# Folding a pooling branch's channel map into its projection weights, in a two-layer encoder on eight cores

**Profiler page.** One profiled execution on the slowest core, in us unless ns is written; L12 is line 12 of the kernel. 1 busy time (PEld: TensorE's weight loads), 2 busy tenths in 40 slices (PEclk: granted clock), 3 DMA queues, 4 the chain that ended last, 5 costly groups with the idle time before them and its releaser, 6 DMA issues.

```text
span 2208.5 us, 36917 instructions; the slowest of 8 cores (2173.4 to 2208.5 us)
## 1 busy us (share of the span) xinstructions
PE 1979.4 (90%) x13015; PEld 1063.0 (48%) x13144; DVE 1258.1 (57%) x1417; ACT 830.5 (38%) x1411; POOL 658.8 (30%) x435
## 2 busy tenths in 40 slices
PE   4788798978698999999979988899979799999997
PEld 2344354434555555554634434454454465565563
DVE  2355488969466344344545546889956544344355
ACT  3455555646332111111535565555642211111144
POOL 1055377757320000000003535777752000000000
PEclk9899899989799999999999998999979899999999
DMA  9144489997890330340244536989879033033012
GB/s 207 36 74 80 87 136 165 155 123 137 178 177 1 58 58 1 58 77 1 77 116 72 81 59 115 159 150 166 160 152 219 5 58 47 12 58 43 15 49 105
DMA packets 390290, 205.81 MB, mean 93 GB/s; under 512 B 300128, under 2 KB 368864, under 8 KB 390112
## 3 DMA queue, kind: packets, MB, share of 16 engines
q1 hardware_dynamic: 339696, 127.84, 28.4%
q0 software_dynamic: 50416, 75.60, 22.6%
HBM read 182.85 MB, written 23.10 MB: 93 GB/s over the span
## 4 chain that ended last, share of the span: by engine, by line
PE 73%; DMA 7%; DVE 7%; issue 6%; ACT 4%; SPq 2%; POOL 1%; DVEq 0%; ACTq 0%; POOLq 0%; another core or an unknown queue 0%
PE psb L631 27%; PE psb L646 14%; PE psb L416 5%; PE psb L404 5%; DVE X L993 4%; PE psb L527 3%; PE psb L548 3%; PE psb L497 3%; PE psb L615 3%; PE psb L470 3%; PE psb L534 2%; DMA X<-xT 2%; SPq L1278 2%; DMA MIX<-w_ffn_out 2%; PE psb L557 1%
## 5 line engine op out<-in xcount | busy, mean ns | idle before, releaser
L993 DVE TENSOR_TENSOR_SCAN X<-X,psb 128x656 f32<-128x656 f32 (+16 forms) x264 | 619.3, 2374 | 171.5 <-ACT X L804 171.3
L631 PE MATMUL psb<-H,MIX 128*128 128x512 bf16 (+3 forms) x3476 | 623.5, 338 | 10.7 <-DMA MIX<-w_ffn_out 8.4
L1148 POOL TENSOR_TENSOR X<-X 128x272 bf16<-128x272 f32 (+16 forms) x198 | 389.2, 1969 | 346.0 <-DVE X L993 243.0
L631 PEld LDWEIGHTS psb<-H,MIX 128*128 128x128 bf16 x3520 | 345.5, 98 | 277.0 <-issue 9.6
L868 ACT ACTIVATE FB<-psb 128x384 f32<-128x384 f32 (+3 forms) x220 | 112.3, 513 | 695.4 <-PE psb L631 673.6
L1034 DVE TENSOR_TENSOR MIX<-FB,psb 128x384 bf16<-128x384 f32 (+3 forms) x220 | 127.9, 582 | 421.5 <-PE psb L631 413.7
L646 PE MATMUL psb<-MIX 128*128 128x384 bf16 (+3 forms) x1748 | 316.2, 339 | 12.9 <-DVE MIX L1034 12.3
L804 ACT ACTIVATE X<-psb 128x800 f32<-128x800 f32 (+10 forms) x356 | 289.9, 833 | 88.9 <-PE psb L470 45.2
L1046 DVE TENSOR_TENSOR X<-X,psb 128x384 f32<-128x384 f32 (+3 forms) x480 | 273.4, 582 | 49.9 <-PE psb L646 32.2
L646 PEld LDWEIGHTS psb<-MIX 128*128 128x128 bf16 x1760 | 173.1, 98 | 148.5 <-issue 14.0
L1178 POOL DMA_DIRECT2D MIX<-w_ffn_in x24 | 21.3, 889 | 669.2 <-PE psb L646 662.4
(11 more groups left out here) (104 smaller groups left out, 1548.2 us busy)
## 6 DMA issues: line engine op xcount, KB each, us to landing
WB<-w_gates POOLq DMA_DIRECT2D x32, 768.0 KB, 8.2
MIX<-w_ffn_in POOLq DMA_DIRECT2D x20, 1024.0 KB, 15.6
MIX<-w_ffn_out POOLq DMA_DIRECT2D x10, 1024.0 KB, 21.8
X<-xT SPq DMA_DIRECT2D x4, 2048.0 KB, 32.3
X<-xT SPq DMA_DIRECT2D x4, 1536.0 KB, 24.8
WB<-w_in POOLq DMA_DIRECT2D x4, 1024.0 KB, 26.1
MIX<-w_in POOLq DMA_DIRECT2D x4, 1024.0 KB, 27.4
WB<-w_out POOLq DMA_DIRECT2D x4, 1024.0 KB, 13.1
```

The lines of the kernel that those rows point to most:

```text
L631: ins = e.matmul(PS(b[gu], 0, t1 - t0), lhsT=MIX[:, o_:o_ + 128], rhs=H(kc, t0, t1), start=kc == 0, stop=kc == 7)
L993: e.tensor_tensor_scan(out=left, data0=left, data1=PS(7, 0, 1, 0, nq).to_broadcast([nq, n]), initial=1.0, op0=ALU.mult, op1=ALU.add).then_ ...
L1148: e.tensor_tensor(out=weights(u, hh, nq)[:, 0:n], in0=stick(u, nq)[:, hh, 0:n], in1=stick(u, nq)[:, hh, 1:n + 1], op=ALU.subtract).then_in ...
```

**Starting point.**

| what | value |
|---|---|
| measured time, median of 3 (lowest to highest) | 2354.94 us (2207.07 to 2514.96) |
| profiled execution: its time, its span | 2210.04 us, 2208.5 us |
| spans of the 8 cores, granted TensorE clock | 2173.4 to 2208.5 us, 0.956 to 0.964 |
| busy over the span: TensorE, VectorE, ScalarE, GpSimd | 90%, 57%, 38%, 30% |
| 200 to 300 us: TensorE busy, granted clock; VectorE, ScalarE busy | 82.06 us, 0.88; 54.09, 60.36 us |
| 1250 to 1345 us: granted clock | 0.94 |
| TensorE idle before u, band and mix (L416, L431, L435, L453) until an eviction of u, band or mix (L770, L779, L785), both layers | 6.1 + 4.9 + 4.2 + 3.7 + 2.6 + 0.4 + 0.3 = 22.2 us |
| mix matmuls (L453), median of one | x40, 337 ns |
| eight 512-column matmuls of L416 in a row | 1.89 us |
| copies L779, evictions L785 of 512 columns | 589 ns, 692 ns |
| TensorE's wait for the k weights of layer 1 (L404), up to 1153.0 us | 11.7 us |
| first attention scores of layer 0 (L470) | at 97.9 us |

**Computes.**

```python
h = rms_norm(x, norm1_g)
q, k, v, u, gate_pre = split(h @ w_in, ...)        # u: 512 channels, 4 groups of 128
# pool_mixer, group g with window w = 2, 4, 8, 16:
cur = cs[t];  lag = cs[t - w]                      # cs: cumulative sum of u over time
diff = (cur - lag) / min(t + 1, w) - u             # trailing mean minus the token
a = (diff @ mix[g]) * scale                        # 128 x 128 map of each group
merged = g_pool * (a @ w_branch_pool) + g_sb * (s @ w_branch_sb)
x = x + merged @ w_out
```

**Patch.** The host passes the pooling columns of the input weights transposed (512 x 1024). On the chip 32 matmuls per layer (8 groups of 4, each 128 x 128 by 128) multiply them by the channel maps, and 8 copies put the product where the plain weights lay before. In layer 0 this happens among the q projections of tile 3, just ahead of attention, in layer 1 between the q and k projections of tile 0, with the load put ahead of those of k and v. The mix step and its copy are gone; the band result is evicted once, with the scale. The neighbour's band matmul now takes the 16 tokens and writes the 16 columns that can be other than zero (contraction rows 128 to 16, columns 128 to 16; for block 1 only the columns change). u has eight places in place of six, and the plan makes the u blocks of the next tile between the bands of this one.

```diff
@@ laid_out
+        early += [(1.73, ('u', kb, None)) for kb in tile_kbs(0)]
         for i in range(5):
-            early += [(1.73, ('u', kb, None)) for kb in tile_kbs(i)]
-            t = 0.5 * share(i)
-            early += [(t, ('band', i, 0)), (t, ('band', i, 1)), (t / 2, ('mix', i, 0)), (t, ('band', i, 2)),
-                      (t / 2, ('mix', i, 1)), (t, ('band', i, 3)), (t / 2, ('mix', i, 2)), (t / 2, ('mix', i, 3))]
+            ahead = [(1.73, ('u', kb, None)) for kb in (tile_kbs(i + 1) if i < 4 else [])]
+            for g in range(4):
+                if g < len(ahead) and g < 3:
+                    early.append(ahead[g])
+                early.append((0.5 * share(i), ('band', i, g)))
+            early += ahead[3:]
@@ U
-            o = kb % 6 // 2 * 2176 + 1024 + kb % 2 * 512
+            o = kb % 8 // 2 * 2176 + 1024 + kb % 2 * 512
@@ TensorE: band
-                    if kb == 1:
-                        ins = e.matmul(PS(b, c0, c0 + nk), lhsT=U(0, g * 128, g * 128 + 128, 16),
-                                       rhs=CST[0:16, gb + 272:gb + 400], start=False, stop=True,
-                                       skip_group_check=True)
-                    else:
-                        ins = e.matmul(PS(b, c0, c0 + nk), lhsT=U(kb - 1, g * 128, g * 128 + 128, 128),
-                                       rhs=CST[:, gb + 128:gb + 256], start=False, stop=True,
-                                       skip_group_check=True)
+                    gp = gb + (272 if kb == 1 else 128) + 112
+                    ins = e.matmul(PS(b, c0 + 112, c0 + 128), lhsT=U(kb - 1, g * 128, g * 128 + 128, 16),
+                                   rhs=CST[0:16, gp:gp + 16], start=False, stop=True, skip_group_check=True)
                 ins.then_inc(*mm_done.event(('band', l, i, g)))
-                freed_by[b] = (act_done, ('d', l, i, g))
-
-            def mix(l, i, g, b):
-                N = tokens(tt(l, i))
+                freed_by[b] = (act_done, ('a', l, i, g))
+
+            def folded(l, kc):
+                pe.wait_ge(wu_in[2], ('u', l))
                 pe.wait_ge(pmx_in, l)
-                pe.wait_ge(act_done, ('d', l, i, g))
-                bank(b)
-                e.matmul(PS(b, 0, N), lhsT=PMX[:, g * 128:(g + 1) * 128], rhs=Dif(g, N),
-                         start=True, stop=True).then_inc(*mm_done.event(('mix', l, i, g)))
-                freed_by[b] = (act_done, ('a', l, i, g))
+                b = next_bank(('fold', l, kc))
+                for g in range(4):
+                    o_ = WUT0 + g * 1024 + kc * 128
+                    ins = e.matmul(PS(b, g * 128, g * 128 + 128), lhsT=MIX[:, o_:o_ + 128],
+                                   rhs=PMX[:, g * 128:g * 128 + 128], start=True, stop=True, skip_group_check=True)
+                ins.then_inc(*mm_done.event(('fold', l, kc)))
+                freed_by[b] = (act_done, ('fold', l, kc))
@@ TensorE's order (ScalarE's alike)
                 for m in range(4):
                     proj_fm(l, 0, m, 'q')
+                if l > 0:
+                    for kc in range(8):
+                        folded(l, kc)
...
                     for m in range(4):
                         proj_fm(l, 3, m, 'q')
+                        folded(l, 2 * m)
+                        folded(l, 2 * m + 1)
                 attention(l)
@@ ScalarE
+            def folded(l, kc):
+                b = home['fold', l, kc]
+                act.wait_ge(mm_done, ('fold', l, kc))
+                e.copy(out=WB[:, 4096 + kc * 512:4608 + kc * 512],
+                       in_=PS(b, 0, 512)).then_inc(*act_done.event(('fold', l, kc)))
+
             def pooled(l, i, g, b):
-                N = tokens(tt(l, i))
+                t0, t1 = tt(l, i)
                 act.wait_ge(mm_done, ('band', l, i, g))
-                if g >= 2:
-                    act.wait_ge(mm_done, ('mix', l, i, g - 2))
-                elif i > 0:
-                    act.wait_ge(mm_done, ('mix', l, i - 1, g + 2))
-                e.copy(out=Dif(g, N), in_=PS(b, 0, N)).then_inc(*act_done.event(('d', l, i, g)))
-
-            def mixed(l, i, g, b):
-                t0, t1 = tt(l, i)
-                act.wait_ge(mm_done, ('mix', l, i, g))
                 pc = PC_PS + l * 4 + g
                 e.activation(out=mixv(A0, g, t0, t1), in_=PS(b, 0, t1 - t0), func=AF.Identity,
                              scale=PRM[:, pc:pc + 1]).then_inc(*act_done.event(('a', l, i, g)))
```

More of the change, by code:

```diff
@@ L56 @@
 WBS0 = 8192
+WUT0 = V0 + 9 * 512
 TILES = [0, 1, 2, 3, 4]
@@ L210, in build_once @@
     cst_d = dt("consts", [128, NCST], F32, kind="ExternalInput").ap()
-    w_in_d = dt("w_in", [DEPTH, D, 2048], F32, kind="ExternalInput").ap()
+    wuT_d = dt("w_poolT", [DEPTH, 512, D], F32, kind="ExternalInput").ap()
+    w_in_d = dt("w_in", [DEPTH, D, 1536], F32, kind="ExternalInput").ap()
     pmix_d = dt("pool_mix", [DEPTH, 4, 128, 128], F32, kind="ExternalInput").ap()
@@ L347, in U @@
         def U(kb, c0, c1, nk):
-            o = kb % 6 // 2 * 2176 + 1024 + kb % 2 * 512
+            o = kb % 8 // 2 * 2176 + 1024 + kb % 2 * 512
             return FB[0:nk, o + c0:o + c1]
-        def Dif(g, N):
-            o = 3 * 2176 + 1024 + g % 2 * 512
-            return FB[:, o:o + N]
         @block.tensor
@@ L410, in proj_tok @@
                 nk = b1 - b0
-                pe.wait_ge(wu_in[2 if kind == 'u' else 3], (kind, l))
+                if kind == 'u':
+                    pe.wait_ge(act_done, ('fold', l, 7))
+                else:
+                    pe.wait_ge(wu_in[3], ('v', l))
                 pe.wait_ge(dve_done, ('h1', l, tile_of(kb), 7))
@@ L574, in attention @@
                             band(l, a, b, fill_bank[kind, a, b])
-                        elif kind == 'mix':
-                            mix(l, a, b, fill_bank[kind, a, b])
                         elif kind == 'ga':
@@ L767, in copy_u @@
                 act.wait_ge(mm_done, ('u', l, kb))
-                if kb >= 6:
-                    act.wait_ge(mm_done, ('band', l, tile_of(kb - 5), 3))
+                if kb >= 8:
+                    act.wait_ge(mm_done, ('band', l, tile_of(kb - 7), 3))
                 e.copy(out=U(kb, 0, 512, nk), in_=PS(b, 0, 512, 0, nk)).then_inc(*act_done.event(('u', l, kb)))
+            def folded(l, kc):
[3 more added lines that the diff above has]
+                       in_=PS(b, 0, 512)).then_inc(*act_done.event(('fold', l, kc)))
             def pooled(l, i, g, b):
-                N = tokens(tt(l, i))
+                t0, t1 = tt(l, i)
                 act.wait_ge(mm_done, ('band', l, i, g))
-                if g >= 2:
-                    act.wait_ge(mm_done, ('mix', l, i, g - 2))
-                elif i > 0:
-                    act.wait_ge(mm_done, ('mix', l, i - 1, g + 2))
-                e.copy(out=Dif(g, N), in_=PS(b, 0, N)).then_inc(*act_done.event(('d', l, i, g)))
-            def mixed(l, i, g, b):
-                t0, t1 = tt(l, i)
-                act.wait_ge(mm_done, ('mix', l, i, g))
                 pc = PC_PS + l * 4 + g
@@ L840, in beside @@
                         pooled(l, a, b, fill_bank[kind, a, b])
-                    elif kind == 'mix':
-                        mixed(l, a, b, fill_bank[kind, a, b])
                     else:
@@ L975, in attention @@
                 ins.then_inc(*dve_done.event(('blank', l)))
-                dve.wait_ge(act_done, ('q', l, 3, 3) if l == 0 else ('v', l, 2))
+                dve.wait_ge(act_done, ('fold', l, 7) if l == 0 else ('v', l, 2))
                 e.memset(PS(7, 0, 1), 0.0).then_inc(*dve_done.event(('zero', l)))
@@ L1091, in _, with load_pool_weights @@
             pool = Engine(e)
-            def load_pmx(l):
+            def load_pool_weights(l):
+                e.dma_start(out=MIX[:, WUT0:WUT0 + 4096].rearrange("p (g k) -> p g k", k=1024),
+                            in_=wuT_d[l].rearrange("(g c) k -> c g k", c=128)).then_inc(*wu_in[2].event(('u', l), 16))
                 if l > 0:
@@ L1191, in _ @@
                 if l > 0:
+                    load_pool_weights(l)
                     pool.wait_ge(mm_done, ('fo', l - 1, 5, 4, 7))
@@ L1194, in _ @@
                 load_in_slab(l, 1024, MIX[:, VW0:VW0 + 4096], 3, 'v')
-                load_in_slab(l, 1536, WB[:, 4096:8192], 2, 'u')
-                load_pmx(l)
-                if l > 0:
+                if l == 0:
+                    load_pool_weights(l)
+                else:
                     e.dma_start(out=CST[:, 576:576 + NBAND], in_=cst_d[:, 576:NCST]).then_inc(*cst_in.event(('bands', l), 16))
@@ L1269, in _ @@
                     if kb == 8 and hp == 0:
-                        sp.wait_ge(mm_done, ('mix', l, 4, 3))
+                        sp.wait_ge(mm_done, ('band', l, 4, 3))
                     for hh in range(2):
@@ L1366, in make_in_maps @@
         consts=host_consts(),
-        w_in=f(np.asarray(w_in, np.float32)[:, :, 0:2048]), pool_mix=f(pool_mix), w_branch_sb=f(w_branch_sb),
```

(3 more changed lines are left out.)

**Outcome.** Run time went down by 1.1%.

The changed kernel takes 0.9892 of the time before (95% interval 0.9869 to 0.9914): 1.1% or 24 us faster.

A forecast was written before the change was run, and what follows sets the result against it. TensorE, the fullest engine between score matmuls, sets the time. -7 - 16 + 3.5 + 19 is about 0, and 3 to 5 us may come back: 2203 us from 2207 us, 8 in 10 within 2178 to 2223 us.

The forecast's parts named there:

- the gain from the removed step and the new order: Attention sweeps: 40 fewer mix matmuls save 7 us; u made a tile ahead removes some 16 of 22.2 us waits.
- the cost of the narrow neighbour matmul: 60 band pairs per layer: each takes 0.26 to 0.27 us instead of 0.11 us, +19 us in both layers.
- the clock: Granted clock, 0.88 from 200 to 300 us, gets slightly better; together with ACT's saved copies 3 to 5 us back.
- ScalarE's relief: ACT is spared 20 us of copies; together with a slightly better granted clock 3 to 5 us back.
- The folding: 32 small matmuls, 8 copies per layer: about 3.5 us ahead of layer 0's attention, hidden in layer 1's 11.7 us wait.

**Why the prediction was wrong, and where it was right.**

The prediction was 2203 us against 2207 us, in effect no change; measured was 1.1% less, with an interval that leaves out no change, though the time lies in the range given. Two terms of its sum were mis-sized, both in the same direction: the gain from the removed step and the new order was put too low, the cost of the narrow neighbour matmul too high.

- **The main cause of the gain is the removed mix step.** Per tile and channel group, TensorE made the band result, waited until ScalarE had copied it, and multiplied it by the channel map; the next user of that bank waited for the second copy. With this step alone taken out of the kernel before, and nothing else changed, the kernel took 0.9884 of the time, 25.6 us less; the whole change took 0.9892. Query blocks 3 to 8, in which the step runs in both layers, became 27.6 us shorter.
- **That term was forecast at 23 us together with the new order (7 us of columns, 16 us of waits); it was about 36 us**, some of it by the clock, for which and for ScalarE's relief the forecast had another 3 to 5 us. The 36 us are 25.6 us for the step and 10 us for making u a tile ahead of its bands, which is what the changed kernel lost with the old order put back. The step that failed was taking the profile's waits as all that TensorE loses, and then counting on only 16 of their 22.2 us; in fact all but 1.5 us of them went. A wait is counted from the modelled end of the matmul ahead of it. These rows of the kernel before show a mix matmul and what follows:

```profile
207.10 0.32 PE L453 MATMUL psb<-FB 128*128 128x384 bf16 x1
208.51 0.22 PE L435 MATMUL psb<-CST,FB 128*128 128x128 bf16 x1 [1.09 <-ACT FB L779]
```

  The wait reads 1.09 us, but from start to start it is 1.41 us, and 384 columns need 0.16 us (the usual step between such matmuls): 1.25 us are lost. Each core of the kernel before has 35 waits for an eviction of u, band or mix. As read they make 20 to 22 us, the time beyond the columns 26 to 28 us, 0.17 us more for each; after the change 2.1 us of it are left. So with the step gone and the new order about 25 us of lost time went where 16 us had been forecast. The Trainium skill says this of the view (Perfetto Trace Analysis, Tensor Engine Instruction): the end of a matmul in a trace is an estimate from its size, not an observation. The rows above agree: they print 0.32 us for a matmul that elsewhere is followed after 0.16 us.
- **The narrowed neighbour matmul costs, as forecast, but half as much.** The pace was right: 0.27 us for a pair against 0.11 us. As a sum over 120 pairs that gave 19 us. With the 128-row form put back the kernel was only 10 us faster (0.9847 against 0.9892 of the time before). The failed step is adding an engine's extra time to a stretch where it also waits: of 17.5 us saved between the band matmuls 6.6 us came back as longer steps, waits for transposes and evictions above all, right behind them, and 2.3 us at other matmuls.
- **What makes it slow is the turn between 16 and 128 rows.** With 128 rows and 16 columns a pair took 0.08 us and the kernel 0.9851 of the time, so it is not the 16 columns. Nor is a 16-row matmul slow behind another one. Where two of them meet in the changed kernel, the second starts after 0.04 us:

```profile
203.42 0.18 PE L442 MATMUL psb<-CST,FB 16*128 16x16 bf16 x1
203.46 0.16 PE L435 MATMUL psb<-CST,FB 16*128 16x16 bf16 x1
203.56 0.23 PE L439 MATMUL psb<-CST,FB 128*128 128x128 bf16 x1
```

  Behind a 128-row matmul a 16-row one starts after 0.16 us, where another 128-row one starts after 0.056 us. Behind a 16-row one of 16 columns a 128-row one starts after 0.11 us, where it is 0.026 us behind 128 rows and 16 columns. The Trainium skill has a rule that may be at work here (TensorEngine Tiling (Array Packing), Key Properties): changing the tiling mode drains the engine. The steps at both turns fit it; whether a change from 128 to 16 rows is such a change of mode, no run here shows.
- **The clock gave more than the 3 to 5 us forecast for it and ScalarE's relief together.** In query blocks 3 to 8 of both layers the time at 1.2 GHz fell from 37.8 to 24.2 us, and the part of it outside TensorE's waits by as much. If TensorE sets the pace there, half of the 13.6 us, 6.8 us, is gain; this is an estimate. It is part of the terms above, not beside them.
- **The folding was sized about right.** Forecast at 3.5 us in layer 0 and nothing in layer 1: the start up to the first scan grew from 99.6 to 101.8 us, and layer 1's 32 matmuls (1.95 us) fell into a wait for weights that shrank from 11.7 to 9.6 us.

Put together from separate runs: -25.6 (mix step) -10 (order) +10 (narrow rows) +2.2 (folding) = -23.4 us, measured -24 us. The 10 us for the order were measured with narrow rows in place. There is a second way to them: the kernel with the mix step left out (old order, 128-row pairs, 0.9884) and the changed kernel with 128-row pairs (new order, 0.9847) differ by 8 us although only the second pays for the folding, so the order and its two more places for u are worth about 10 us with full rows too. The intervals of these two runs overlap (0.9856 to 0.9912 and 0.9825 to 0.9869), so this size is rough; blocks 3 to 8 became 6.7 us shorter between them.

**What to carry to other kernels.**

A step that sends a result from TensorE through another engine and back, in an engine's fixed order, is worth far more than its columns: here the columns of the mix matmuls were 7 us, their steps from start to start summed to 35.3 us, and without them the kernel was 25.6 us faster. Read a wait as the distance of starts less the columns, not as the idle time printed beside it.

Leave the contraction rows of a small matmul as those of its neighbours: cutting them from 128 to 16 cost 10 us here. Cutting only the columns from 128 to 16 neither cost nor gained time that could be measured (0.9851 against 0.9847).

Watch the granted clock where many short, light matmuls stand together: here blocks 7 and 8 of both layers had 41.3 us at 1.2 GHz with the narrow pairs of a tile in a row, and 22.9 us with the pairs spread between u blocks.

**What had not been expected of the hardware.**

- A 16-row matmul between 128-row ones costs 0.16 us more per pair even though it does an eighth of the columns. A 16-column matmul with 128 rows is followed after 0.026 us (median of all), and the Trainium skill (TensorE: Matmul & The Clock Gate, Wait — 56ns, not 53.3ns?) gives about 25 ns as the least distance however few the columns; the band matmuls of this run agree. Nearer starts do occur: two 16-row products with v, each on 64 of the 128 array columns, start 0.003 us apart.
- The granted clock fell without a wait of note. In the changed kernel with the old order of u, where the band pairs of a tile's four groups (one matmul of 128 rows and columns, one of 16 and 16) run in a row, TensorE read as 15.43 us busy of 16 us (205 to 221 us, mean granted clock 0.98), and the next 7 us had a mean of 0.81, which is 2.7 us at 1.2 GHz. The rows are from and to, us, busy us and instructions of TensorE's matmuls and weight loads, VectorE, ScalarE and GpSimd, clock, DMA share, GB/s:

```profile
205.00:221.00 16.00, 15.43 (x123) 8.50 (x118) 8.73 (x5) 10.59 (x18) 9.20 (x6) 0.98 0.35 67
221.00:228.00 7.00, 6.67 (x29) 2.62 (x31) 2.24 (x2) 3.54 (x6) 0.03 (x1) 0.81 0.38 75
```

  It fell again at 237.3 us, behind the sixteen pairs of the next tile. With the pairs between u blocks, as in the changed kernel, it fell in blocks 7 and 8 of layer 0 only once, at 248.9 us. There the last tile's sixteen pairs, which have no u blocks between them, had just ended, and a wait of 6.1 us for a transpose began. On the other cores too the longest low stretch of these blocks begins in or right behind these pairs, ahead of the wait.

  The small waits do not set it off by themselves. The kernel with the mix step left out makes 128-row pairs in the same order as the kernel with the old order of u; it had more waiting in blocks 7 and 8 (12.3 and 11.8 us against 8.6 and 7.9 us), but 8.9 and 8.9 us at 1.2 GHz against 20.0 and 21.3 us, and on all eight cores its longest low stretch in layer 0 begins inside the wait for the transpose. Narrow pairs in a row are what the two differ in there, apart from two more places for u; which of their traits the clock answers to, rows, columns or pace, was not tried apart.
